# Reordering two groups of half-array TensorE matmuls in the RWKV-7 stage of a hybrid decoder step

### What does this kernel compute?

```python
def rwkv7_scan(r, logw, k, v, kk, a, s0):
    def step(S, inp):
        r_t, w_t, k_t, v_t, kk_t, a_t = inp
        sa = jnp.einsum('bhvk,bhk->bhv', S, -kk_t)
        S = (S * jnp.exp(w_t)[:, :, None, :] + sa[..., :, None] * (kk_t * a_t)[..., None, :]
             + v_t[..., :, None] * k_t[..., None, :])
        return S, jnp.einsum('bhvk,bhk->bhv', S, r_t)
    xs = tuple(jnp.moveaxis(t, 1, 0) for t in (r, logw, k, v, kk, a))
    s_final, out = lax.scan(step, s0, xs)
    return jnp.moveaxis(out, 0, 1), s_final
```

### What does the change do?

In `turn1` the loop over the head half becomes the outer one: the four score matmuls of `hp` = 0 come first and then the four of `hp` = 1. In the `seq` stages the two matmuls that add up to one head's output stand next to each other: state part of head 0, value part of head 0, then both of head 1. The order was state 0, state 1, value 0, value 1. Operands, banks, shapes, counts and semaphores stay as they are.

```diff
                     last.then_inc(rw_pe, 1)
-                    for jc in range(4):
-                        for hp, bank in ((0, B0), (1, B1)):
+                    for hp, bank in ((0, B0), (1, B1)):
+                        for jc in range(4):
                             last = mm(bank[:, jc * P:(jc + 1) * P], BK[HP[hp], jc, :, :].rearrange("p s t -> p (s t)"),
                                       AR[HP[hp], jc, :, :].rearrange("p s t -> p (s t)"), start=True, stop=True)
                     last.then_inc(rw_pe, 1)
...
                     for j in range(2):
-                        jc = 2 * j + c
-                        out = B3[:, jc * 64:jc * 64 + 64]
                         for hp in range(2):
-                            mm(out[HP[hp]], STS[c][HP[hp], j, :], AR[HP[hp], jc, 1 - hp, :], start=True, stop=False)
-                        for hp in range(2):
-                            last = mm(out[HP[hp]], UV[:, jc, 64 * hp:64 * hp + 64],
+                            jc = 2 * j + c
+                            out = B3[HP[hp], jc * 64:jc * 64 + 64]
+                            mm(out, STS[c][HP[hp], j, :], AR[HP[hp], jc, 1 - hp, :], start=True, stop=False)
+                            last = mm(out, UV[:, jc, 64 * hp:64 * hp + 64],
                                       AM[:, hp, jc, 64 * (1 - hp):64 * (1 - hp) + 64], start=False, stop=True)
                     if c == 1:
                         last.then_inc(rwp_pe, 1)
```

### What does the profiler show before the change?

How to read it: one execution, slowest core, us unless ns; L and a number is a source line. 1 busy time by engine, 2 the same in 40 slices (tenths; PEclk the granted TensorE clock), 3 DMA queues, 4 the chain that set the end, 5 groups by cost and what they waited for, 6 DMA issues and landing times.

```text
span 1839.4 us, 32572 instructions
## 1 busy us (share of the span) xinstructions
PE 1620.9 (88%) x13599; PEld 1466.3 (80%) x13599; DVE 1048.0 (57%) x2159; ACT 660.7 (36%) x1131; POOL 249.2 (14%) x331
## 2 busy tenths in 40 slices
PE   4799999888998677696988799999899999999995
PEld 2798888677887444574877799988899999999995
DVE  5513456768544555766766344576665566655554
ACT  2313333223332322333333344333444444533332
POOL 4411111111111200231333410100000000000000
PEclk9899999879999666797998899999999999999998
DMA  8211001101112244321121344443464545564441
GB/s 311 52 46 35 24 24 40 43 28 51 47 44 107 83 147 135 102 77 35 56 81 47 118 133 132 138 135 117 137 178 147 159 118 147 148 182 133 145 143 64
DMA packets 276426, 188.07 MB, mean 102 GB/s; under 512 B 7823, under 2 KB 264320, under 8 KB 275256
## 3 DMA queue, kind: packets, MB, share of 16 engines
q1 hardware_dynamic: 265602, 159.48, 29.0%
q0 software_dynamic: 7728, 23.27, 3.8%
q10 hardware_dynamic: 2950, 3.24, 0.5%
HBM read 172.82 MB, written 13.18 MB: 101 GB/s over the span
## 4 chain that ended last, share of the span: by engine, by line
PE 70%; DVE 17%; ACT 7%; issue 4%; DMA 2%; SPq 0%; POOL 0%; DVEq 0%; ACTq 0%; POOLq 0%
PE bank L1321 17%; PE bank L1322 16%; PE bank L1323 16%; PE bank L1257 3%; ACT WHI L1897 2%; PE bank L1732 2%; PE bank L1733 2%; DVE WLO L2371 2%; PE bank L1494 1%; PE bank L1487 1%; PE bank L1496 1%; PE bank L1343 1%; PE bank L1664 1%; PE bank L1721 1%; DMA ADAW<-in_w_ada 1%
## 5 line engine op out<-in xcount | busy, mean ns | idle before, releaser
L2371 DVE TENSOR_TENSOR WLO<-RAW,WHI 128x1024 fp32r<-128x1024 f32 (+4 forms) x235 | 247.1, 1052 | 270.4 <-ACT WHI L1897 268.6
L1897 ACT CAST WHI<-RAW 128x1024 fp32r<-128x1024 f32 (+4 forms) x294 | 266.3, 910 | 241.8 <-PE bank L1323 211.3
L1321 PE MATMUL bank<-HAH,WHI 128*128 128x384 f32 (+1 forms) x832 | 276.6, 333 | 12.7 <-DVE HAL L2552 6.2
L1322 PE MATMUL bank<-HAL,WHI 128*128 128x384 f32 (+1 forms) x832 | 273.2, 328 | 0.0
L1323 PE MATMUL bank<-HAH,WLO 128*128 128x384 f32 (+1 forms) x832 | 272.6, 328 | 0.0
L1321 PE MATMUL bank<-HHI,WHI 128*128 128x344 f32 x568 | 191.1, 336 | 10.7 <-DVE HLO L2588 6.6
L1073 POOL TENSOR_TENSOR WLO<-RAW,WHI 128x1024 fp32r<-128x1024 f32 (+1 forms) x59 | 125.1, 2123 | 453.4 <-ACT WHI L1897 453.4
L1322 PE MATMUL bank<-HLO,WHI 128*128 128x344 f32 x568 | 184.9, 325 | 0.0
L1323 PE MATMUL bank<-HHI,WLO 128*128 128x344 f32 x568 | 184.6, 325 | 0.0
L1321 PE MATMUL bank<-MIXR,WHI 128*128 128x384 f32 (+2 forms) x528 | 173.0, 328 | 12.7 <-DVE WLO L2371 3.8
L1321 PEld LDWEIGHTS bank<-HAH,WHI 128*128 128x128 f32 x832 | 159.5, 192 | 16.7 <-issue 15.8
(11 more groups left out here) (569 smaller groups left out, 2837.2 us busy)
## 6 DMA issues: line engine op xcount, KB each, us to landing
RAW<-in_w_gate SPq DMA_DIRECT2D x66, 512.0 KB, 3.9
RAW<-in_w_up SPq DMA_DIRECT2D x66, 512.0 KB, 4.0
RAW<-in_w_ada SPq DMA_DIRECT2D x32, 512.0 KB, 4.1
RAW<-in_w_in SPq DMA_DIRECT2D x26, 512.0 KB, 3.9
RAW<-in_w_out SPq DMA_DIRECT2D x24, 512.0 KB, 3.6
RAW<-in_w_down SPq DMA_DIRECT2D x32, 384.0 KB, 3.2
RAW<-in_w_down SPq DMA_DIRECT2D x32, 320.0 KB, 2.9
ADAW<-in_w_ada SPq DMA_DIRECT2D x8, 1024.0 KB, 20.4
```

The lines of the kernel that those rows point to most:

```text
L1321: mm(bank[:, 0:w], whi[:, k, :], hi_k, start=(k == 0), stop=False)
L1322: mm(bank[:, 0:w], whi[:, k, :], lo_k, start=False, stop=False)
L1897: a.copy(w_split(i)[0][:, 0:nk, :], RAW[u % NRAW][:, 0:nk, :]).then_inc(w_hi, 1)
L2371: v.tensor_tensor(wlo[:, 0:nk, :], RAW[u % NRAW][:, 0:nk, :], whi[:, 0:nk, :].bitcast(F32), ALU.subtract).then_inc(w_lo, 1)
```

### How fast was the old version?

| | us |
|---|---|
| median of 3 runs | 1836.14 |
| lowest, highest | 1834.66, 1841.2 |
| profiled execution: its time | 1841.2 |
| profiled execution: its span | 1839.4 |
| TensorE busy in the span | 1620.9 (88%) |
| VectorE busy | 1048.0 (57%) |
| ScalarE busy | 660.7 (36%) |
| TensorE's share of the chain that ended last | 70% |

### Did it help?

New time over old: 1.0149, so slower.

| | before | after |
|---|---|---|
| median, us | 1837.58 (4 runs) | 1868.59 (4 runs) |
| lowest to highest, us | 1834.66 to 1841.2 | 1856.07 to 1875.66 |
| ratio, 95% interval | | 1.0149, 1.012 to 1.0178 |
| profiled execution: time / span, us | 1841.2 / 1839.4 | 1860.99 / 1859.2 |
| TensorE busy, us | 1620.9 | 1643.8 |

The kernel became 1.5% slower: by the ratio 27 us, 22 to 33. The two medians of the table, of four runs each, lie 31 us apart; over all 21 runs of the changed kernel the median is 1864.88 us, 27 us above before. The profiled execution of after is one of its faster ones, so the two spans differ by only 19.8 us.

The account below looks back on a forecast made before the run. TensorE was taken as nearly the bound, busy 388 of 442 us. Scores (5 to 8 us) and outputs (4 us) made 9 to 12 us, about 8 us exposed: 1844 us, range 1835 to 1855 us.

Parts of the forecast that it names:

- the price of a change: Output matmuls in `seq`: four half/whole-array changes per j instead of two, 0.07 us each; 0.13 us more for each of 32, 4 us.
- three quarters exposed: Of 9 to 12 us added TensorE time, idle time hides part; about 8 us was taken to lengthen the kernel.
- the scores: Score matmuls in `turn1`: four in a row on one half lose overlap, adding 0.6 us a block, 5 to 8 us in all.
- The other side: 1833 us if half-array changes cost nothing new and the adds were hidden or repaid by back-to-back accumulation into one bank.

### Why was the prediction wrong?

The forecast was 1844 us, about 8 us slower, in a range of 1835 to 1855. The kernel took 1868.59 us against 1837.58 (ratio 1.0149, 1.012 to 1.0178). The direction held, the size did not.

**The main cause** is the order of the output matmuls. The output of a head is a state matmul over 64 rows of the array plus a value matmul over 128 rows. These two kinds now follow each other one by one, and each group between two changes takes 0.26 us at full clock. A chunk (64 tokens, sixteen in all) had four groups of one row span and now has eight: 1.06 us became 2.05 us. With this order alone, the scores as before, the kernel took 1868.16 us against 1839.63. With the state matmuls made 128 rows wide in the same order, the eight matmuls took 0.61 us and the kernel 1829.57 us; the width of the rows is the one thing that differs between the two. With the adds into fresh PSUM data taken away instead, the value part going to other columns, it stayed at 1866.64 us. In the changed kernel the loading of weights (PEld) pauses for 0.06 to 0.07 us at each change:

```profile
224.58 0.19 PEld L1548 LDWEIGHTS bank<-AR,ST 64*64 64x64 f32 x2
224.83 0.19 PEld L1549 LDWEIGHTS bank<-AM,UV 128*64 128x64 f32 x2
225.09 0.19 PEld L1548 LDWEIGHTS bank<-AR,ST 64*64 64x64 f32 x2
```

With 128 rows throughout it does not pause between these groups. That the array empties in the pause is an explanation; no run tests it apart from the pause. The Trainium skill says in "TensorEngine Tiling (Array Packing)", section "Key Properties", that changing the tiling mode, and not just the tile, drains TensorE. The traces agree: 0.26 us for each change between 64 and 128 rows, and no such step where one half follows the other in one mode (0.12 us from group to group with 128 rows throughout).

**Step that failed: the price of a change.** The prediction put 0.07 us down to each change of row span, beside 0.095 us for each matmul, and so expected 0.13 us more for each pair of heads in a chunk, 4 us in all. Measured: four steps of 0.26 us, 1.03 us for each pair of heads, 0.50 more than before at full clock and 0.80 at the lower one ((3.23 - 1.64) / 2). Over 32 of them that is 18.9 us in place of 4. The mistake was to let the matmul's own time and the price of the change add up as two terms that scale by number. The two matmuls of a group did not follow each other in the kernel before: they ran side by side, each on its half of the array. The timeline cut to the first hundredths of a us of a group shows the first records of two matmuls under way before the change (223.43 to 223.45 us) and of one after it (224.60 to 224.62 us):

```profile
223.41 0.27 PE L1548 MATMUL bank<-AR,ST 64*64 64x64 f32 x2
```
```profile
224.58 0.27 PE L1548 MATMUL bank<-AR,ST 64*64 64x64 f32 x1
```

So the 0.27 us of a group was the time of one matmul with one change, and the second matmul rode along for nothing. Taking groups of two apart then doubles the time. Read so, the trace of before would have given 0.26 x 4 more for a chunk, 16 x 1.04 = 17 us, before any exposure. The 0.095 us for a matmul was too high as well: it is a quarter of the 0.38 us that four matmuls of 128 rows take up to the first state matmul, and that time holds a change too. With the state matmuls made 128 rows wide the same four passed on after 0.28 us.

**Step that failed: three quarters exposed.** The forecast took a quarter of the added TensorE time as hidden in its idle time. The two stages grew by 5.8 + 18.9 = 24.6 us in the trace, the stretch from the first score matmul to the last output group by 25.0 us, and the time by 22 to 33 us. The idle time of TensorE in that stretch went from 46.9 to 48.0 us: nothing was hidden. The chain of waits of the changed kernel runs through the output matmuls one by one (start us, us, what):

```profile
224.65 0.25 PE bank L1548 x2
224.90 0.26 PE bank L1549 x2
225.16 0.25 PE bank L1548 x2
225.41 0.26 PE bank L1549 x2
```

The idle time has other causes, which stayed: TensorE's waits for ScalarE ahead of the matmuls at L1494, in the inversion, are 17.1 us before and 17.2 us after, those for VectorE ahead of the 128-row matmuls at L1541, which update the state, 13.4 and 14.7 us. After the second chunk of a block VectorE copies the outputs, and its wait for the last value matmul grew as well (who waited for the value matmuls, before and then after: us, times):

```profile
  DVE PR L2795: 5.3, 8
```
```profile
  DVE PR L2794: 14.9, 8
```

**Step that held in size: the scores.** Four matmuls in a row on the same half of the array were to cost 0.6 us more a block, 5 to 8 us in all, because the halves no longer work at once. Measured: 1.09 to 1.64 us a block at full clock, 5.8 us in all in the trace, and with this part alone 1846.55 us against 1839.63 (8.5 us by the ratio, 4.8 to 12.1). Lost overlap is the cause: in the first half microsecond of the stage half as many records have started (before, 229.73 to 230.26 us, and after, 232.89 to 233.42 us):

```profile
229.72 0.71 PE L1464 MATMUL bank<-PR,BK 64*128 64x128 f32 x8
```
```profile
232.88 0.71 PE L1464 MATMUL bank<-PR,BK 64*128 64x128 f32 x4
```

"TensorE: Matmul & The Clock Gate" of the Trainium skill, section "The mechanism", has matmuls on different row groups run at the same time, and the 68 ns a record of before agree. But the halves still overlap in part, so the forecast's sum, sixteen records one behind another at 107 ns, came near 1.64 us partly by luck. In the changed kernel's trace the second half starts 0.55 us after the first, when the first has started five of its eight records, and the stage takes 0.55 us more. Without any overlap it would take about 2.1 us (an estimate: twice the 0.88 us from a half's first to its last start, 0.11 us between the halves and 0.20 us to the next matmul). That the scores now write four times in a row into one bank is not what slows them: within one half the records follow each other by 0.11 us before and after. And 8 x 0.55 = 4.4 us is the part at full clock; the rest of the 5.8 us comes from blocks at the lower clock, the first above all, whose stage took 3.02 us against 1.61.

**The other side** that the prediction named, a gain by adding right behind a write into the same bank, is absent: with and without the add the steps are 0.26 us.

What stays open: the scores alone and the outputs alone add up to 37 us (8.5 + 28.5) and both together to 27 us, with intervals of 4 to 6 us each way. In the traces the stretch from the first score matmul to the last output group grew by 6.5, 25.9 and 25.0 us. The profiles also differ in how many chunks fell into the 1.2 GHz level, six of sixteen before and in the changed kernel and eight with the outputs alone, so part of the spread is the clock. No run here pins it.

### What carries over to other kernels?

Count the changes of row span in TensorE's program order, not the matmuls: at 0.26 us for each group of these fp32 matmuls at full clock, matmuls over 64 rows are to be gathered into as few groups as the data allow, and a small matmul beside wide ones is sometimes better widened than kept narrow. Within a group of half-array matmuls, give the halves work in turn. Before you divide a group's time by its matmuls, look in the timeline how many of them start together: what runs side by side shares one price, and the price belongs to the group.

### What did the runs show of the hardware that was not expected?

- A group of 64-column fp32 matmuls between two changes of row span takes 0.26 us from start to start at full clock and 0.40 us at a granted clock of 0.5, with one matmul in it or with two. The step from 64 to 128 columns at 128 rows takes 0.26 us as well.
- Adding into a PSUM region that the matmul just ahead has written cost nothing that shows: eight 128-row matmuls, every second of which adds so, took 0.61 us, 0.076 us each.
- Matmuls on different halves of the array need not start in program order: with 128 rows throughout, head 1's state matmul starts before head 0's value matmul, which precedes it in the program (four state records from 224.27 us, four value records from 224.39 us).
- Twice the rows were cheaper than half: the eight output matmuls of a chunk take 0.61 us with 128 rows throughout and 1.06 us in the order of before with 64 and 128 rows in turn by pairs, and the kernel is 10 us faster (ratio 0.9947, 0.9929 to 0.9965). That variant adds both heads' state products; with the other head's half of an operand held at zero it would be the same sum, which was not tried, and what the zeros would cost the other engines is not known.
